# Three attention tiles of the out-projection started inside the mixer stage of block 2

**Trace summary.** The page is one execution under the profiler, slowest core; times in us unless marked ns, Lnnn a source line. Parts: engine busy times, 40 slices in busy tenths (PEclk is TensorE's granted clock), DMA queues, the critical chain, the costliest instruction groups (busy, mean ns, idle before and its releaser), DMA issues. The chain is left out here.

```text
span 3537.0 us, 43785 instructions
## 1 busy us (share of the span) xinstructions
PE 3435.2 (97%) x17880; PEld 2738.0 (77%) x17880; DVE 2131.5 (60%) x2903; ACT 1264.2 (36%) x1857; POOL 696.6 (20%) x406
## 2 busy tenths in 40 slices
PE   8999998999999999998999999999999999999999
PEld 7888765788878888765888877777888877878887
DVE  7655566665466555566755477776544567755444
ACT  4222346522243222246522245455222344452221
POOL 3342002253303432002344303300000021000000
PEclk9999999999999999999999999999999999999999
DMA  5443221343424443311444322102333321023332
GB/s 189 144 133 126 84 74 37 135 139 128 136 97 134 136 136 123 104 48 51 150 134 141 122 96 77 43 14 72 96 97 100 96 78 42 15 72 96 98 99 84
DMA packets 99016, 351.27 MB, mean 99 GB/s; under 512 B 12864, under 2 KB 13120, under 8 KB 97920
## 3 DMA queue, kind: packets, MB, share of 16 engines
q1 hardware_dynamic: 98816, 348.47, 30.1%
HBM read 345.89 MB, written 2.45 MB: 98 GB/s over the span
## 5 line engine op out<-in xcount | busy, mean ns | idle before, releaser
L420 ACT ACTIVATE w_hi<-raw 128x1024 fp32r<-128x1024 f32 (+2 forms) x538 | 556.5, 1037 | 1784.3 <-PE ps L339 1701.7
L337 PE MATMUL ps<-xs_hi,w_hi 128*128 128x512 f32 x2304 | 907.1, 394 | 1.9 <-DVE arena L1342 1.9
L339 PE MATMUL ps<-xs_hi,w_lo 128*128 128x512 f32 x2304 | 899.0, 390 | 0.0
L338 PE MATMUL ps<-xs_lo,w_hi 128*128 128x512 f32 x2304 | 898.9, 390 | 0.0
L430 DVE TENSOR_TENSOR w_lo<-raw,w_hi 128x1024 fp32r<-128x1024 f32 (+2 forms) x538 | 673.7, 1253 | 148.8 <-ACT w_hi L420 148.4
L337 PEld LDWEIGHTS ps<-xs_hi,w_hi 128*128 128x128 f32 x2304 | 434.0, 188 | 103.6 <-issue 14.0
L338 PEld LDWEIGHTS ps<-xs_lo,w_hi 128*128 128x128 f32 x2304 | 434.1, 188 | 93.2 <-issue 3.6
L339 PEld LDWEIGHTS ps<-xs_hi,w_lo 128*128 128x128 f32 x2304 | 434.1, 188 | 90.8
L337 PE MATMUL ps<-hd_hi,w_hi 128*128 128x512 f32 x1280 | 500.9, 391 | 1.7 <-DVE hd_lo L1077 1.7
L339 PE MATMUL ps<-hd_hi,w_lo 128*128 128x512 f32 x1280 | 498.6, 390 | 0.0
L338 PE MATMUL ps<-hd_lo,w_hi 128*128 128x512 f32 x1280 | 498.5, 389 | 0.0
(11 more groups left out here) (506 smaller groups left out, 4164.9 us busy)
## 6 DMA issues: line engine op xcount, KB each, us to landing
raw<-in_ffn_gu SPq DMA_DIRECT2D x264, 512.0 KB, 3.8
arena<-in_ada SPq DMA_DIRECT2D x64, 768.0 KB, 5.5
raw<-in_ffn_dn SPq DMA_DIRECT2D x96, 448.0 KB, 3.3
raw<-in_in_t SPq DMA_DIRECT2D x60, 512.0 KB, 3.6
raw<-in_ffn_dn SPq DMA_DIRECT2D x48, 512.0 KB, 3.5
raw<-in_out SPq DMA_DIRECT2D x32, 512.0 KB, 3.7
raw<-in_pleg SPq DMA_DIRECT2D x16, 512.0 KB, 3.6
raw<-in_in_r SPq DMA_DIRECT2D x8, 512.0 KB, 3.5
```

The lines of the kernel that those rows point to most:

```text
L337: T.matmul(bank, lhs_hi(k), rhs_hi(k), start=(first and k == 0), stop=False)
L338: T.matmul(bank, lhs_hi(k), rhs_lo(k), start=False, stop=False)
L339: mm = T.matmul(bank, lhs_lo(k), rhs_hi(k), start=False, stop=(last and k == kt - 1))
L420: A.activation(self.hi[:, n % HL, 0:size], raw[:, n % RAW, 0:size], ACT.Copy).then_inc(self.high_done, 1)
```

**Starting point.**

| what | before |
|---|---|
| median of 3 runs | 3536.12 us (3535.09 to 3543.05) |
| profiled execution, its own time | 3538.86 us |
| its span, from first to last instruction | 3537.0 us |
| PE busy | 3435.2 us, 97% of the span |
| DVE busy | 2131.5 us, 60% |
| ACT busy | 1264.2 us, 36% |
| mean granted TensorE clock | 0.99 |

**Computes.**

```python
def hybrid_mixer(h, positions, w_in, ...):
    ...
    out_a = sliding_window_attention(aq, ak, av, sinks)
    ...
    out_b = rmsnorm_2(o_b, hgrn_norm) * jax.nn.silu(bg...)
    ...
    out_c = rmsnorm_2(o_c, gdn_norm) * jax.nn.silu(cg...)
    ...
    mixed = jnp.concatenate([out_a, out_b, out_c], axis=-1)
    return mixed @ w_out

def second_block(x, c, ...):
    for l in range(DEPTH):
        ...
        x = x + gt_m * y
        h = rmsnorm_2(x, norm_ffn[l]) * (1 + sc_f) + sh_f
        x = x + gt_f * swiglu_2(h, w_gate[l], w_up[l], w_down[l])
    return x
```

**Patch.** The first three attention tiles (0, 1, 2) are split, and multiplied into the first two outputs, already in the mixer stage, in PSUM banks 2 and 3.

- ACT makes the three copies to `ys.hi` right after squaring chunk 1's output, once HGRN's outputs are done on PE.
- DVE makes the low half of tile 0 after the state of chunk 1, of tile 1 after the new values of chunk 2, and of tile 2 after the state of chunk 2.
- PE gets three more steps behind HGRN's, one for each tile, with six matmuls each; each waits for the low half of the tile and for the low halves of weight tiles 0 and 1.
- `ProjectOut` leaves these three tiles out of its own list for j = 0 and 1, and its banks are numbered so that these outputs are in banks 2 and 3.

```diff
+    EARLY_TILES, EARLY_BANKS = (0, 1, 2), (2, 3)
...
+            self.BANKS = (2, 3, 4, 5, 2, 3, 2, 3) if begun else (4, 5, 2, 3, 4, 5, 4, 5)
...
             for j in range(self.AHEAD):
                 ring.ready(pe, self.n0 + j)
-                self.part(pe, j, self.early, True, False)
+                if j < len(EARLY_BANKS) and self.begun:
+                    self.part(pe, j, self.early[len(self.begun):], False, False)
+                else:
+                    self.part(pe, j, self.early, True, False)
...
             self.late.act_squares(act)
-            self.act_high(act, 0)
+            if not self.begun:
+                self.act_high(act, 0)
             ring.high(act, self.n0)
-            for i in range(1, len(self.early)):
+            for i in range(max(1, len(self.begun)), len(self.early)):
                 self.act_high(act, i)
...
         def dve(self, dve):
-            self.dve_low(dve, 0)
+            if not self.begun:
+                self.dve_low(dve, 0)
             ring.low(dve, self.n0)
-            for i in range(1, len(self.early)):
+            for i in range(max(1, len(self.begun)), len(self.early)):
                 self.dve_low(dve, i)
...
                     mm.then_inc(o_done, 1)
                     yield
+                pe.wait_ge(lev_copied, 4 * NL)
+                for k in EARLY_TILES:
+                    pe.wait_ge(early_low, k + 1)
+                    for b, bank in enumerate(EARLY_BANKS):
+                        ring.ready(pe, n0 + b)
+                        w_hi, w_lo = ring.tile(ring.hi, n0 + b), ring.tile(ring.lo, n0 + b)
+                        split_products(ps[bank][:, :], lambda i: w_hi(k), lambda i: w_lo(k), lambda i: ys.hi[:, k, :],
+                                       lambda i: ys.lo[:, k, :], 1, first=(k == 0), last=False)
+                    yield
...
                     A.activation(o_sq[:, :, j * P:(j + 1) * P], o[:, :, j * P:(j + 1) * P], ACT.Square)
+                    if j == 1:
+                        act.wait_ge(o_done, 2)
+                        for k in EARLY_TILES:
+                            A.activation(ys.hi[:, k, :], yv[:, k, :], ACT.Copy).then_inc(early_high, 1)
                     yield
...
+                def tile_low(k):
+                    dve.wait_ge(early_high, k + 1)
+                    V.tensor_tensor(ys.lo[:, k, :], yv[:, k, :], ys.hi[:, k, :].bitcast(F32), ALU.subtract).then_inc(early_low, 1)
...
                          .then_inc(v_ready, 1)
+                    if j == 2:
+                        tile_low(1)
                     yield
...
                                                in1=ps[6][:, c * HD:(c + 1) * HD], op0=ALU.mult, op1=ALU.add).then_inc(s_ready, 1)
+                    if j >= 1:
+                        tile_low(2 * j - 2)
                     yield
...
-            out = ProjectOut(st, to_f3, LateDelta(st, l, parts), tiles_of(modc[l], 16))
+            out = ProjectOut(st, to_f3, LateDelta(st, l, parts), tiles_of(modc[l], 16), EARLY_TILES)
```

More of the change, by code:

```diff
@@ L1190, in dve_output, with __init__ @@
             low(dve, 7)
+    EARLY_TILES, EARLY_BANKS = (0, 1, 2), (2, 3)
     class ProjectOut:
         AHEAD = 4
-        BANKS = (4, 5, 2, 3, 4, 5, 4, 5)
-        def __init__(self, st, emit, late, gates=None):
-            self.emit, self.gates, self.late = emit, gates, late
+        def __init__(self, st, emit, late, gates=None, begun=()):
+            self.emit, self.gates, self.late, self.begun = emit, gates, late, begun
+            self.BANKS = (2, 3, 4, 5, 2, 3, 2, 3) if begun else (4, 5, 2, 3, 4, 5, 4, 5)
             self.n0 = ring.take(DT)
@@ L1215, in part @@
                                   lambda i: ys.hi[:, tiles[i], :], lambda i: ys.lo[:, tiles[i], :], len(tiles),
-                                  (lambda i: pe.wait_ge(self.low, self.order.index(tiles[i]) + 1)) if j == 0 else None,
+                                  (lambda i: pe.wait_ge(self.low, self.order.index(tiles[i]) + 1 - len(self.begun))) if j == 0 else None,
                                   first=first, last=last)
@@ L1265, in dve_low @@
             k = self.order[i]
-            dve.wait_ge(self.high, i + 1)
+            dve.wait_ge(self.high, i + 1 - len(self.begun))
             V.tensor_tensor(ys.lo[:, k, :], yv[:, k, :], ys.hi[:, k, :].bitcast(F32), ALU.subtract).then_inc(self.low, 1)
         def dve(self, dve):
-            self.dve_low(dve, 0)
+            if not self.begun:
+                self.dve_low(dve, 0)
             ring.low(dve, self.n0)
-            for i in range(1, len(self.early)):
+            for i in range(max(1, len(self.begun)), len(self.early)):
                 self.dve_low(dve, i)
@@ L2643, in mixer2 @@
             n_scaled = st.sem("n_scaled")
+            early_high, early_low = st.sem("early_high"), st.sem("early_low")
             order_a, order_b = Order(V, st.sem("order_a")), Order(V, st.sem("order_b"))
```

**Forecast.** PE, busy 97% of the span, was taken as the bound. Losses 4.0 + 4.4, gains 2.0 + 2.6 and clock 2 x 2.2 gave +8.2 us: median 3544.3, range 3537 to 3552.

**Effect.** The kernel needs nearly the same time, 0.2% more.

| | before | changed |
|---|---|---|
| median of 16 runs each | 3536.30 us (3534.36 to 3549.11) | 3547.07 us (3544.53 to 3560.44) |
| ratio of the runs | | 1.002, 95% interval 1.0012 to 1.0029 |
| span of the profiled execution | 3537.0 us | 3544.5 us |

The change makes the kernel slower, by 0.20% as the ratio has it (4 to 10 us), with medians 10.8 us apart; the runs of one kernel spread by some 15 us, so the size is known only roughly. The page shows that PE has the same work as before; its first line answers to the earlier trace rows.

The account below looks back on a forecast made before the run.

Parts of the forecast that it names:

- The hold of chunk 2: In the mixer's last chunks, PE's first added step would delay chunk 2's second part, put at 6.0 us after its first.
- The queue argument for DVE: DVE would wait for ACT's first copy until 2406.0, with weight tile 0 and chunk 2's new values queued behind.
- The loss of 4.0 and 4.4 us at full clock: Mixer's last chunks would end later by 4.0 us in the first layer and 4.4 in the second.
- the way from 2410.0 to the end of the chunks: PE's remaining matmuls from weight tile 1's readiness, added at full clock, would end at 2416.1 against 2412.1 before.
- The gain of 2.0 and 2.6 us: Norm sums to output 2 would shorten by this per layer, with root, reciprocal and spread setting its length.
- The clock, 2.2 us per layer: One half-clock spell's price per layer, for two places with little PE work: late chunks and ahead of the spread.
- clock stays up: Rival: same delays in the mixer and out-projection but no half-clock spell, +3.8 us, 3539.9; chance 0.27.
- Half clock throughout: Rival: every PE burst from the first added matmuls to the spread at 1.2 GHz, +15.8 us, 3551.9; chance 0.09.
- Not slower: Rival: added matmuls fit the chunks' idle time if weight tiles 0 and 1 are early, -4.6 us, 3531.5; chance 0.09.

Follow-up runs that it names:

- run 7: Changed kernel with matmuls of no use in PE's three idle places: mixer tail 13.19 us in both layers, against 14.56 and 14.68.
- Run 5: Changed kernel with ACT, DVE and PE reordered for the queues and the spread behind output 2: median 3532.13 us, ratio 0.9969 to the kernel before.
- run 1: Changed kernel with DVE's weight-tile low halves ahead of the attention tiles' low halves: mixer tail 12.43 us in both layers, against 14.56 and 14.68.
- Run 3: Changed kernel with only the first output begun in the mixer, nine matmuls in place of eighteen: mixer tail 10.10 and 11.24 us.
- run 2: Changed kernel with PE's three added steps behind the last chunk: mixer tail 14.90 and 15.18 us, against 14.56 and 14.68.

**Why the prediction was right.**

The median lies in the range. Slower by over 0.2% had 0.54, within 0.2% had 0.42; the ratio of 1.0020 lies on that border, and the medians are 0.30% apart. The steps:

- **The hold of chunk 2: right.** Counted from chunk 2's first part, the second output's products were put at 5.3 us and came at 5.29; the first at 3.1 and 3.25. Chunk 2's second part was put at 6.0 and came at 6.87, or 6.19 at full clock (run 7). The queue argument for DVE stands in the rows as told: the wait for ACT, then weight tile 0 behind it at 2406.23. Run 5 shows that undoing the order undoes most of the loss: its tail is 9.24, against 8.57 and 8.13 before.
- **The loss of 4.0 and 4.4 us at full clock: a little small.** Run 7 has it at 13.19 - 8.57 = 4.6 and 13.19 - 8.13 = 5.1. The term that was mis-sized is the way from 2410.0 to the end of the chunks: I added matmul times end to end, and each turn from one group to the next cost more (three matmuls to L3076 0.90, where I took 0.7; 6.74 in all to the end of the last L3080, where I took 6.1).
- **The gain of 2.0 and 2.6 us: right,** at 2.03 and 2.67, and for the reason given: PE idles 2.94 and 2.96 us ahead of the spread. The table load ran before the sums were done, and the ACTIVATE started 0.01 us behind it. The shorter copies on ACT are 1.56 us of the gain: the root starts 1.92 us after the norm sums and not 3.48. The other 0.47 and 1.11 are that the kernel before, at clocks of 0.83 and 0.77, came to the spread that much later than the reciprocal allowed. On the drain that the Trainium skill adds to a switch, in "ScalarE: Activation LUTs", section "What ACT_TABLE_LOAD costs", this trace again shows none.
- **The clock, 2.2 us per layer: right in the sum, by luck.** It came to 4.5 us in both layers, uneven in its parts: 2.97 in the first, with a spell in either place, and 1.49 in the second. So a spell cost 1.4 to 1.6 us and not 2.2, and there were three and not two. The rival "clock stays up" fell with the granted 0.88 of both tails; run 7 shows that it would have given +5.0 and not +3.8. "Half clock throughout" fell too: the tail's clock was back by 2413, with PE full. So the rule of the Trainium skill's "TensorE: Matmul & The Clock Gate", section "HAM oscillation", holds here for some bursts and not for all: in run 1, with waits of 0.82 and 1.54 us, for none in the tail.
- **"Not slower" fell,** and the point named for it, weight tile 0 behind the new wait, was only a part of the reason. In run 1 weight tile 0 is ahead of that wait, and the tail at full clock is still 3.9 and 4.3 us longer than before: weight tile 1, which the rival named too, is as late on ACT. Run 5 is its mechanism in a kernel made for it, and is faster.

What the prediction didn't say: the place of the added matmuls decides what they cost. Six stand ahead of chunk 2's second part, and with what they wait for they hold it by 4.86 us (6.19 in run 7, 1.33 before), which is the loss of 4.6 and 5.1 to within 0.3 us. The other twelve, 2.7 us of PE, went mostly into the waits that the chain had before: from chunk 2's second part to the end of the last chunk it is 5.84 us in run 7 and 6.07 before, some 5.15 if the kernel before had kept its clock (an estimate). Run 3, with six matmuls there, has 4.82. The sum held all this, and named no part of it.

**What to carry to other kernels.**

Idle time between the links of a chain takes work only if that work is ready when the wait begins. Here twelve matmuls went into the old waits for little, and six that waited themselves delayed the next link by their own length and by what they waited for, on each engine that carries it. Before moving work, list for each engine what stands behind the new wait, and put the chain's own instructions first, the helpers after them and the moved work last. Then look what is late next: here the reciprocal took PE's place, and one step's order had to move with the tiles.

**What the runs showed that I had not expected.**

Matmuls of no use made the changed kernel's tail 1.4 and 1.5 us shorter (run 7): they filled its waits, and the clock was 1.00. And freeing PE from a hold gave nothing (run 2): the chunks were done 4.4 us earlier, with the eighteen matmuls, 4.1 us at full clock, now behind them, but the clock fell to half, and the tail came out 0.3 and 0.5 us longer than the change's.
